# Encoder layer on one core: lone items of the FFN-up stage with P4 ahead of P3, P5 read from PSUM by VectorE, and the piece's low part moved forward

## The chip, the cores and the metric

One core of a Trainium2 chip. The metric is the device time of the whole program in microseconds; the lower the better. Engines: TensorE (PE), VectorE (DVE), ScalarE (ACT), GpSimd (POOL) and SyncE (SP, which only issues DMAs here).

## The reference

A hybrid encoder layer for two groups of tokens (256 and 1024, handled as T = 1280 columns), width 1024: attention and mLSTM branches, a merge, and then a gated FFN of width 2816, which is where the change lies:

```
a, gate = jnp.split(h2 @ w_ffn_up, 2, axis=-1)
a = centred_depthwise_conv(a, ffn_conv_w, ffn_conv_b)
f = jax.nn.gelu(a, approximate=True) * gate
x = x + rmsnorm(f @ w_ffn_down, post_ffn_norm)
```

All is float32.

## The kernel before

Each float32 matrix product is made of three matmuls on a split of both operands in a high and a low part: high x high, high x low, low x high. For a weight block, ScalarE rounds the raw block to its high part and GpSimd (or VectorE) subtracts it from the raw block for the low part.

The FFN's upward projection is done in 22 tiles of 128 output rows, each with a value half (a) and a gate half. The first 6 (FRONT) are computed plainly for the first part of the columns. The other work is in 22 "items" (ITEMS). An item multiplies a 2x2 block matrix of weights by a 2x2 block matrix of activations with seven products instead of eight (Strassen's scheme in Winograd's form): P1 = A11 B11, P5 = S1 T1, P6 = S2 T2, P2 = A12 B21, P7 = S3 T3, P3 = S4 B22, P4 = A22 T4, where S1 to S4 are sums of the four weight blocks and T1 to T4 sums of the activations. A product here is 12 matmuls: 4 tiles deep, three each. It is summed in a PSUM bank: P1 and P2 in one bank (P2 on top of P1), P6 and P7 in one, P5 and P3 in one, P4 alone (BANK_OF, L136). Columns come in two chunks c of 640 and 644 tokens (c = 0 and 1), each of two halves of 320 or 322.

Items 0 to 15 (BOTH = 16) do both chunks. Items 16 to 21 do the second chunk only, since the first was done by FRONT. These are the "lone items". Items 16 to 20 also have the list PIECES_LONE (L119): a piece of the operand for the downward projection that comes after is loaded from DRAM (f_scratch), split by ScalarE (piece_hi, L1803, tile "side", instruction at L1808) and by VectorE (piece_lo, L3035, instruction at L3039). Items 16, 18 and 20 have a piece of 512 columns, 17 and 19 one of 1024.

Every engine runs its queue in the order of the code, and engines wait for each other by counting semaphores. What each does for a lone item i:

- TensorE (loop at L3821): P1, P5, P6, P2, P7, P3, P4 in this order. The hi parts run first (L3285, L3286), then the four matmuls with the low part of the weights (L3289). bank_ready (L3762) makes each product wait until the bank it writes or adds to has been read: P1 for ScalarE's reading of P2 of the item before; P5 for VectorE's of P3; P6 for P7; P4 for P4; P2 for P1 copied out; P7 for VectorE's reading of P6; P3 for ScalarE's copy of P5.
- ScalarE (loop at L1818): copies P5 to kept_products (L1826), high parts of A11, S1, S3, S2 of item i + 1 (L1790), copies P2 to a_s (L1847), high parts of A12, A22 (L1790), the piece's high part (L1808), the convolution's middle tap (middle_tap, L1675, instruction at L1678), which waits for P3's sum on VectorE, high part of S4, the copy of P1 of item i + 1 (L1816), and the gelu (L1682, instruction at L1685), which waits for the outer taps.
- VectorE (loop at L3092): P6 + P1 to kept_products (L3098); block_sums(i + 1) (L2927: S1 at L2937, S2 at L2939, S3 at L2940); low part of A11 (L3090); P7 is added (L3118); the P5 copy plus that sum (L3122); P3 plus the P6 sum to a_s (L3128), the rest of the convolution's input; S4 (last_block_sum, L2942, instruction at L2947), which waits for P3 because it overwrites S4's raw block; the piece's low part (L3039); the two outer taps (outer_taps, L2899: L2903 and L2906, in front of which it waits for the middle tap); P4 is added (L3139); the gate times gelu in two halves (L3148, L3149), after the gelu.
- GpSimd (item_lo, L1531, instruction at L1543): low parts of S1, S3, S2, A12, A22, S4 of item i + 1, two instructions each. In front of S2 it waits for all four block sums, S4 included (L1538, L1539).
- SyncE stores the result to f_scratch, loads the next pieces and the next weight units; a unit's slot is free once P2 or P4 of its item is done.

product_done, item_act and item_dve (L233 to L253) count at which value of the semaphores g_done, g_act and g_dve a step of an item is over. Item 21, the last, has no piece in this list and leads into the downward projection.

## Time and profile before

| what | us |
|---|---|
| median of 3 runs | 2381.99 |
| lowest, highest of the 3 | 2381.91, 11978.82 |
| the profiled execution | 2382.38 |
| its span in the profile | 2380.6 |
| TensorE busy | 2344.0 |
| VectorE busy | 1549.6 |
| GpSimd busy | 1279.2 |
| ScalarE busy | 908.5 |

The span is what the profile covers, from the first instruction to the last; the profiled execution's own time is 1.8 us longer. Rows in order of time give the start in us from the span's start, the duration, the engine, the line, what is written and read, the shape, and in brackets how long the engine had been idle before it and what released it. Two VectorE instructions may overlap by some hundredths of a microsecond; the second starts before the first is through. The lone items lie between 2010 and 2088 us. The granted clock of TensorE there is 1.00 of its 2.4 GHz.

### The profile page before, as it was taken

Reading aid. Unit: us, or ns where it says so; the run is one execution under the profiler, and the core shown is the slowest. Engines: PE = TensorE matmul, PEld = TensorE weight load, DVE = VectorE, ACT = ScalarE, POOL = GpSimd, SP = SyncE. Lnnn points to the kernel's source line nnn. Section 1 sums busy time; section 2 is a strip of 40 time slices with the busy share of each in tenths; the row PEclk is TensorE's granted clock in tenths of the full one; section 3 lists DMA queues with packets and bytes.
Section 4 is the critical chain, followed back from the end, with each engine's and each line's share of the span. In section 5 each row is a group of like instructions: output and inputs, shape, how many; then the busy total and the mean of one; then the engine's idle time right before and its main releaser. Section 6 shows DMA issues by size and latency. Waiting matters only on the chain.

```text
span 2380.6 us, 37146 instructions
## 1 busy us (share of the span) xinstructions
PE 2344.0 (98%) x13738; PEld 2121.9 (89%) x13738; DVE 1549.6 (65%) x2698; ACT 908.5 (38%) x1861; POOL 1279.2 (54%) x1556
## 2 busy tenths in 40 slices
PE   7999999999999999999999999999999999999998
PEld 6888888888888888888888899999999999989886
DVE  6734467545674547755786643999777787966447
ACT  5212443224442244324644112554433334542433
POOL 3365522555225641346452548797455555976676
PEclk9999999999999999999999999999999999999999
DMA  3133211331113211223354443332444434488873
GB/s 139 52 104 94 70 37 27 109 95 50 39 38 107 93 52 32 76 74 126 126 167 157 142 150 120 126 115 89 154 146 140 156 129 146 138 268 281 286 230 120
DMA packets 186956, 285.66 MB, mean 120 GB/s; under 512 B 14344, under 2 KB 126824, under 8 KB 186776
## 3 DMA queue, kind: packets, MB, share of 16 engines
q1 hardware_dynamic: 139320, 241.99, 30.7%
q10 hardware_dynamic: 47456, 41.31, 6.0%
q8 instruction: 109, 1.79, 0.3%
q14 instruction: 71, 0.58, 0.1%
HBM read 203.48 MB, written 79.68 MB: 119 GB/s over the span
## 4 chain that ended last, share of the span: by engine, by line
PE 87%; DVE 5%; DVEq 3%; DMA 2%; ACT 1%; POOL 1%; issue 1%; SPq 0%; ACTq 0%
PE ps L3274 15%; PE ps L3276 15%; PE ps L3275 15%; PE ps L3829 3%; PE ps L3831 3%; PE ps L3830 3%; PE ps L3341 3%; PE ps L3339 3%; PE ps L3340 3%; PE ps L3285 3%; PE ps L3289 3%; PE ps L3286 3%; PE ps L3538 2%; PE ps L3446 2%; PE ps L3558 2%; PE ps L3572 1%
## 5 line engine op out<-in xcount | busy, mean ns | idle before, releaser
L3274 PE MATMUL ps<-ht_h,unit_h 128*128 128x512 f32 (+1 forms) x1408 | 504.1, 358 | 1.2 <-POOL unit_l L1395 0.8
L3276 PE MATMUL ps<-ht_h,unit_l 128*128 128x512 f32 (+1 forms) x1408 | 498.8, 354 | 0.0
L3275 PE MATMUL ps<-ht_l,unit_h 128*128 128x512 f32 (+1 forms) x1408 | 498.5, 354 | 0.0
L1374 POOL TENSOR_TENSOR unit_h<-unit_raw,colt 128x256 fp32r<-128x256 f32 x320 | 209.4, 684 | 274.7 <-DMA unit_raw<-w 274.4
L3274 PEld LDWEIGHTS ps<-ht_h,unit_h 128*128 128x128 f32 x1408 | 266.4, 189 | 37.5 <-POOL unit_l L1395 2.0
L3276 PEld LDWEIGHTS ps<-ht_h,unit_l 128*128 128x128 f32 x1408 | 266.1, 189 | 37.2
L3275 PEld LDWEIGHTS ps<-ht_l,unit_h 128*128 128x128 f32 x1408 | 266.4, 189 | 35.1 <-issue 0.2
L1378 POOL TENSOR_TENSOR unit_l<-unit_raw,unit_h 128x256 fp32r<-128x256 f32 x320 | 245.5, 798 | 11.7 <-issue 0.4
L1543 POOL TENSOR_TENSOR unit_l<-unit_raw,unit_h 128x256 fp32r<-128x256 f32 x164 | 157.3, 984 | 91.8 <-DVE unit_raw L2940 91.8
L1543 POOL TENSOR_TENSOR sum_l<-sum_raw,sum_h 128x256 fp32r<-128x256 f32 x132 | 137.5, 1061 | 93.8 <-DVE sum_raw L2947 79.0
L1464 POOL TENSOR_TENSOR v_high<-v_raw,colt 128x256 fp32r<-128x256 f32 x40 | 27.0, 675 | 230.8 <-DVE o_st L2455 230.8
L2268 ACT ACTIVATE prob<-prob,small 128x384 f32<-128x384 f32 (+1 forms) x160 | 89.8, 563 | 113.1 <-DVE small L2657 113.1
L1583 POOL TENSOR_TENSOR block_l<-block_raw,block_h 128x256 fp32r<-128x256 f32 x120 | 107.2, 931 | 47.0 <-ACT block_h L1896 47.0
L3285 PE MATMUL ps<-operands,unit_h 128*128 128x320 f32 (+1 forms) x420 | 125.5, 311 | 4.2 <-DVE kept_products L3098 3.2
L3286 PE MATMUL ps<-operands,unit_h 128*128 128x320 f32 (+1 forms) x420 | 124.9, 309 | 0.0
L3339 PE MATMUL ps<-unit_h,ht_h 128*128 128x512 f32 x312 | 123.3, 395 | 0.0
L2644 DVE SCALAR_TENSOR_TENSOR prob<-absrel,slope,ps 128x384 f32<-128x384 f32 (+1 forms) x160 | 79.0, 556 | 67.8 <-PE ps L3558 38.6
L3341 PE MATMUL ps<-unit_h,ht_l 128*128 128x512 f32 x312 | 121.7, 390 | 0.0
L3340 PE MATMUL ps<-unit_l,ht_h 128*128 128x512 f32 x312 | 121.6, 390 | 0.0
L3039 DVE TENSOR_TENSOR side<-side_raw,side 128x1536 fp32r<-128x1536 f32 (+2 forms) x40 | 64.6, 1647 | 56.3 <-ACT side L1808 56.1
L3274 PE MATMUL ps<-operands,unit_h 128*128 128x322 f32 (+1 forms) x320 | 99.8, 312 | 0.3
L1574 POOL TENSOR_TENSOR down_l<-down_raw,down_h 128x256 fp32r<-128x256 f32 x88 | 82.6, 973 | 32.4 <-DVE s_stage L3078 20.9
(412 smaller groups left out, 6507.5 us busy)
## 6 DMA issues: line engine op xcount, KB each, us to landing
unit_raw<-w SPq DMA_DIRECT2D x149, 512.0 KB, 3.9
bw<-exponent_rows_scratch ACTq DMA_DIRECT2D x40, 256.0 KB, 3.6
down_raw<-wdn SPq DMA_DIRECT2D x24, 384.0 KB, 4.5
side_raw<-side_sum_scratch SPq DMA_DIRECT2D x24, 384.0 KB, 6.2
block_raw<-weight_sum_scratch SPq DMA_DIRECT2D x16, 576.0 KB, 4.3
gate_scratch<-g_st SPq DMA_DIRECT2D x28, 256.0 KB, 3.4
stage<-f_scratch SPq DMA_DIRECT2D x28, 256.0 KB, 3.0
side_sum_scratch<-stage SPq DMA_DIRECT2D x14, 512.0 KB, 2.9
```

The costliest lines, as they stand in the source:

```text
L1374: nc.gpsimd.tensor_tensor(unit_h[:, slot, k:k + 2], unit_raw[:, slot, k:k + 2], one_col.unsqueeze(2).to_broadcast([P, 2, P]), ALU.mult)
L1378: last = nc.gpsimd.tensor_tensor(unit_l[:, slot, k:k + 2], unit_raw[:, slot, k:k + 2], unit_h[:, slot, k:k + 2].bitcast(F32), ALU.subtract)
L1543: last = nc.gpsimd.tensor_tensor(lo[:, k:k + 2], raw[:, k:k + 2], hi[:, k:k + 2].bitcast(F32), ALU.subtract)
L1583: last = nc.gpsimd.tensor_tensor(blk_l[n][:, a:b], blk_raw[n][:, a:b], blk_h[n][:, a:b].bitcast(F32), ALU.subtract)
L3274: mm(out_ap, wh, hi(k + k_first), start=first and k == 0, stop=False, skip_group_check=skip)
L3275: mm(out_ap, wh, lo(k + k_first), start=False, stop=False, skip_group_check=skip)
L3276: ins = mm(out_ap, wl, hi(k + k_first), start=False, stop=last and k == kts - 1, skip_group_check=skip)
L3285: mm(out_ap, unit[0](k), hi(k), start=first and k == 0, stop=False, skip_group_check=skip)
L3286: mm(out_ap, unit[0](k), lo(k), start=False, stop=False, skip_group_check=skip)
L3339: mm(ps[:, bank, :], ht_h[:, k, t], unit_h[:, 0:4, k], start=k == 0, stop=False)
L3340: mm(ps[:, bank, :], ht_h[:, k, t], unit_l[:, 0:4, k], start=False, stop=False)
L3341: ins = mm(ps[:, bank, :], ht_l[:, k, t], unit_h[:, 0:4, k], start=False, stop=k == KT - 1)
```

## The change

It concerns items 16 to 20 (a new function lone(i)); items 0 to 15 and item 21 keep their order. In a lone item:

- TensorE runs P4 sixth and P3 seventh.
- ScalarE no longer copies P5. VectorE reads P5 from PSUM and adds the P7 sum in one instruction. P3, which writes the same bank, waits for that instruction.
- VectorE's order behind P7's sum is now: P5, the piece's low part, P4, P3, the last block sum, the outer taps, the gate.
- The counts (item_act, item_dve, by_vector, by_scalar) follow.

```diff
-PRODUCTS_LONE = ["P1", "P5", "P6", "P2", "P7", "P3", "P4"]
+PRODUCTS_LONE = ["P1", "P5", "P6", "P2", "P7", "P4", "P3"]
+PRODUCTS_LAST = ["P1", "P5", "P6", "P2", "P7", "P3", "P4"]
...
+def lone(i):
+
+    return BOTH <= i < ITEMS - 1
...
 def products_of(i):
-    return PRODUCTS if i < BOTH else PRODUCTS_LONE
+    return PRODUCTS if i < BOTH else PRODUCTS_LONE if lone(i) else PRODUCTS_LAST
...
-                for c in cs:
+                for c in cs if not lone(i) else ():
                     act.wait_ge(g_done, product_done(i, "P5", c))
                     nc.scalar.activation(kept_of(i, 2, c), ps[:, BANK_OF["P5"] + c, 0:SIDE[c]], ACT.Copy).then_inc(g_act, 1)
...
+                def first_half(c):
+
                     dve.wait_ge(g_done, product_done(i, "P3", c))
                     if i:
                         dve.wait_ge(c_cv, conv_of(i - 1, c) + 1)
                     out = a_s[0][:, 322:642] if c == 0 else a_s[1][:, SIDE[1]:W1]
                     V.tensor_tensor(out, ps[:, BANK_OF["P3"] + c, 0:SIDE[c]], kept_of(i, 1, c), ALU.add).then_inc(g_dve, 1)
-                if i + 1 < ITEMS:
+
+                def fourth(c):
+
+                    dve.wait_ge(g_done, product_done(i, "P4", c))
+                    V.tensor_tensor(kept_of(i, 0, c), ps[:, BANK_OF["P4"] + c, 0:SIDE[c]], kept_of(i, 0, c), ALU.add).then_inc(g_dve, 1)
+
+                dve.drain()
+                if lone(i):
+                    dve.wait_ge(g_done, product_done(i, "P5", 1))
+                    V.tensor_tensor(kept_of(i, 2, 1), ps[:, BANK_OF["P5"] + 1, 0:SIDE[1]], kept_of(i, 0, 1), ALU.add).then_inc(g_dve, 1)
+                    for n in PIECES_LONE[i - BOTH]:
+                        piece_lo(n)
+                    fourth(1)
+                    first_half(1)
                     last_block_sum(i + 1)
-                for n in PIECES_LONE.get(i - BOTH, ()) if i < ITEMS - 1 else PIECES_LAST[1]:
-                    piece_lo(n)
+                else:
...
+                elif lone(i):
+                    pe.wait_ge(g_dve, item_dve(i, 4, c))
                 else:
                     pe.wait_ge(g_act, item_act(i, 1, c))
```

VectorE in item 16, before, from the sum of P7 to the first gate product; sum_raw_151 is S4, side_1_157 the piece, a_s_154 the convolution's input, cv_156 its output:

```order
L3118 TENSOR_TENSOR kept_products<-ps,kept_products 128x322 [waits product_done]
L3122 TENSOR_TENSOR kept_products<-kept_products 128x322 [waits product_read_by_scalar]
L3128 TENSOR_TENSOR a_s_154<-ps,kept_products 128x322 [waits c_conv,product_done]
L2947 TENSOR_TENSOR sum_raw_151<-unit_raw,sum_raw_150 128x512 [waits product_done]
L3039 TENSOR_TENSOR side_1_157<-side_raw_1_182,side_1_157 128x512 [waits side_hi]
L2903 SCALAR_TENSOR_TENSOR cv_156<-a_s_154,colt,cv_156 128x641 [waits c_middle_tap]
L2906 SCALAR_TENSOR_TENSOR cv_156<-a_s_154,colt,cv_156 128x641
L3139 TENSOR_TENSOR kept_products<-ps,kept_products 128x322 [waits product_done]
L3148 TENSOR_TENSOR cv_156<-cv_156,kept_products 128x319 [waits c_gelu]
```

And in the changed kernel (its line numbers are other ones; L3139 there is P4's sum as well, by chance):

```order
L3127 TENSOR_TENSOR kept_products<-ps,kept_products 128x322 [waits product_done]
L3144 TENSOR_TENSOR kept_products<-ps,kept_products 128x322 [waits product_done]
L3048 TENSOR_TENSOR side_1_157<-side_raw_1_182,side_1_157 128x512 [waits side_hi]
L3139 TENSOR_TENSOR kept_products<-ps,kept_products 128x322 [waits product_done]
L3134 TENSOR_TENSOR a_s_154<-ps,kept_products 128x322 [waits c_conv,product_done]
L2956 TENSOR_TENSOR sum_raw_151<-unit_raw,sum_raw_150 128x512 [waits product_done]
L2912 SCALAR_TENSOR_TENSOR cv_156<-a_s_154,colt,cv_156 128x641 [waits c_middle_tap]
L2915 SCALAR_TENSOR_TENSOR cv_156<-a_s_154,colt,cv_156 128x641
L3175 TENSOR_TENSOR cv_156<-cv_156,kept_products 128x319 [waits c_gelu]
```

The second row was a sum of two SBUF inputs and now has one in PSUM; the piece's part comes third instead of fifth, P4's sum fourth instead of eighth, and P3's sum and S4's stand behind both.

TensorE in item 16 before, at the joint of the sixth and seventh product; sum_h_145 and sum_l_148 are S4's parts (P3), unit_h a part of A22 (P4):

```order
L3289 MATMUL ps<-operands_123,sum_l_148 128x322 [waits w_blocks_lo]
L3289 MATMUL ps<-operands_123,sum_l_148 128x322 x3
L3285 MATMUL ps<-operands_123,unit_h 128x322 [waits product_read_by_vector,w_blocks_hi]
L3286 MATMUL ps<-operands_123,unit_h 128x322
L3285 MATMUL ps<-operands_123,unit_h 128x322
```

The same place in the changed kernel:

```order
L3316 MATMUL ps<-operands_123,unit_l 128x322 [waits w_blocks_lo]
L3316 MATMUL ps<-operands_123,unit_l 128x322 x3
L3312 MATMUL ps<-operands_123,sum_h_145 128x322 [waits product_read_by_vector,w_blocks_hi]
L3313 MATMUL ps<-operands_123,sum_h_145 128x322
L3312 MATMUL ps<-operands_123,sum_h_145 128x322
```

P3 and P4 have changed places, and P3's first matmul waits for a reading by VectorE where it waited for one by ScalarE.

## Rows read from the trace of the kernel before

**Rows 1.** Busy time of each engine over the whole span (page, part 1)
```profile
PE 2344.0 (98%) x13738; PEld 2121.9 (89%) x13738; DVE 1549.6 (65%) x2698; ACT 908.5 (38%) x1861; POOL 1279.2 (54%) x1556
```

**Rows 2.** Items 16, 18, 19, sum: stretch, length, busy us of PE, PEld, DVE, ACT, POOL
```profile
2014.98:2027.57 12.59, 12.59 (x87) 12.59 (x86) 11.57 (x16) 7.26 (x13) 9.31 (x10) 1.00 0.58 186
...
2041.42:2054.73 13.31, 12.66 (x84) 12.48 (x84) 12.30 (x15) 7.14 (x13) 12.08 (x13) 1.00 0.49 164
2054.73:2068.57 13.84, 12.78 (x85) 12.48 (x84) 12.73 (x15) 7.46 (x13) 12.61 (x13) 1.00 0.51 156
...
sum 66.91, PE 64.28 PEld 63.34 DVE 61.66 ACT 37.58 POOL 58.71; mean PE 12.86 PEld 12.67 DVE 12.33 ACT 7.52 POOL 11.74
```

**Rows 3.** TensorE's waits in the lone items: engine line waited for: us, times, longest
```profile
PE ps L3285 <- DVE kept_products L3098: 3.2, 4, 1.1
PE ps L3285 <- ACT kept_products L1816: 1.0, 1, 1.0
```

**Rows 4.** TensorE: first matmul of P7, item 18 (start, us, operation, idle before it)
```profile
2042.07 0.39 PE L3285 MATMUL ps<-operands,unit_h 128*128 128x322 f32 x1 [0.93 <-DVE kept_products L3098]
```

**Rows 5.** VectorE in order of time, item 18, piece of 512 columns
```profile
2041.42 0.49 DVE L3098 TENSOR_TENSOR kept_products<-ps,kept_products 128x322 f32<-128x322 f32 x1 [0.16 <-issue]
...
2045.52 0.49 DVE L3118 TENSOR_TENSOR kept_products<-ps,kept_products 128x322 f32<-128x322 f32 x1
2046.10 0.98 DVE L3122 TENSOR_TENSOR kept_products<-kept_products 128x322 f32<-128x322 f32 x1
2047.00 0.48 DVE L3128 TENSOR_TENSOR a_s<-ps,kept_products 128x322 f32<-128x322 f32 x1
2047.58 0.69 DVE L2947 TENSOR_TENSOR sum_raw<-unit_raw,sum_raw 128x512 f32<-128x512 f32 x1
2048.18 1.23 DVE L3039 TENSOR_TENSOR side<-side_raw,side 128x512 fp32r<-128x512 f32 x1
2049.34 1.36 DVE L2903 SCALAR_TENSOR_TENSOR cv<-a_s,colt,cv 128x641 f32<-128x641 f32 x1
...
2051.91 0.48 DVE L3139 TENSOR_TENSOR kept_products<-ps,kept_products 128x322 f32<-128x322 f32 x1
2052.79 0.83 DVE L3148 TENSOR_TENSOR cv<-cv,kept_products 128x319 f32<-128x319 f32 x1 [0.41 <-ACT cv L1685]
```

**Rows 6.** VectorE, item 19, piece of 1024 columns
```profile
2061.68 1.58 DVE L3039 TENSOR_TENSOR side<-side_raw,side 128x1024 fp32r<-128x1024 f32 x1
2063.19 1.36 DVE L2903 SCALAR_TENSOR_TENSOR cv<-a_s,colt,cv 128x641 f32<-128x641 f32 x1
```

**Rows 7.** ScalarE in order of time, items 18, 19 and 21
```profile
2044.86 0.63 ACT L1790 ACTIVATE unit_h<-unit_raw 128x512 fp32r<-128x512 f32 x1 [1.12 <-DVE unit_raw L2940]
...
2047.28 0.62 ACT L1808 ACTIVATE side<-side_raw 128x512 fp32r<-128x512 f32 x1
...
2060.61 1.05 ACT L1808 ACTIVATE side<-side_raw 128x1024 fp32r<-128x1024 f32 x1
...
2086.96 0.93 ACT L1678 ACTIVATE cv<-a_s,colt 128x641 f32<-128x641 f32 x1 [2.60 <-DVE a_s L3128]
```

**Rows 8.** VectorE, the first half's sum of item 21, and a gate product of item 15
```profile
2014.34 0.48 DVE L3149 TENSOR_TENSOR cv<-cv,kept_products 128x322 f32<-128x322 f32 x1
...
2086.38 0.49 DVE L3128 TENSOR_TENSOR a_s<-ps,kept_products 128x322 f32<-128x322 f32 x1
```

**Rows 9.** Chain of waits, TensorE, end of P2 and P7 of item 16
```profile
2015.59 0.59 PE ps L3289 x4
...
2017.37 0.60 PE ps L3289 x4
```

**Rows 10.** GpSimd in order of time, before item 16 and in item 18
```profile
2005.71 2.59 POOL L1543 TENSOR_TENSOR sum_l<-sum_raw,sum_h 128x256 fp32r<-128x256 f32 x2 [5.98 <-DVE sum_raw L2947]
...
2048.83 2.46 POOL L1543 TENSOR_TENSOR sum_l<-sum_raw,sum_h 128x256 fp32r<-128x256 f32 x2
```

**Rows 11.** TensorE's waits from 2088 us to the end
```profile
PE ps L3829 <- POOL down_l L1574: 1.9, 2, 1.6
```

More of the change, by code:

```diff
@@ L246, in item_act @@
     cs = item_chunks(i)
-    return 3 * sum(len(item_chunks(n)) for n in range(i)) + step * len(cs) + cs.index(c) + 1
+    step -= lone(i) and step > 1
+    return sum((2 if lone(n) else 3) * len(item_chunks(n)) for n in range(i)) + step * len(cs) + cs.index(c) + 1
 def item_dve(i, step, c):
     cs = item_chunks(i)
-    return 4 * sum(len(item_chunks(n)) for n in range(i)) + step * len(cs) + cs.index(c) + 1
+    if lone(i):
+        step = (0, 1, 4, 3, 2)[step]
+    return sum((5 if lone(n) else 4) * len(item_chunks(n)) for n in range(i)) + step * len(cs) + cs.index(c) + 1
 def kept_read(i, c):
@@ L301, in by_vector @@
 def by_vector(*key):
-    return 4 * sum(len(item_chunks(n)) for n in range(ITEMS)) + VECTOR.index(key) + 1
+    return sum((5 if lone(n) else 4) * len(item_chunks(n)) for n in range(ITEMS)) + VECTOR.index(key) + 1
 def by_scalar(p):
-    return 3 * sum(len(item_chunks(n)) for n in range(ITEMS)) + p + 1
+    return sum((2 if lone(n) else 3) * len(item_chunks(n)) for n in range(ITEMS)) + p + 1
 def piece_hi_done(n):
@@ L3128, in _ @@
                     V.tensor_tensor(out, ps[:, BANK_OF["P3"] + c, 0:SIDE[c]], kept_of(i, 1, c), ALU.add).then_inc(g_dve, 1)
-                if i + 1 < ITEMS:
-                    last_block_sum(i + 1)
-                for n in PIECES_LONE.get(i - BOTH, ()) if i < ITEMS - 1 else PIECES_LAST[1]:
-                    piece_lo(n)
+                def fourth(c):
+                    dve.wait_ge(g_done, product_done(i, "P4", c))
+                    V.tensor_tensor(kept_of(i, 0, c), ps[:, BANK_OF["P4"] + c, 0:SIDE[c]], kept_of(i, 0, c), ALU.add).then_inc(g_dve, 1)
+                dve.drain()
+                if lone(i):
+                    dve.wait_ge(g_done, product_done(i, "P5", 1))
[4 more added lines that the diff above has]
+                    first_half(1)
+                    last_block_sum(i + 1)
+                else:
+                    for c in cs:
+                        dve.wait_ge(g_act, item_act(i, 1, c))
+                        V.tensor_tensor(kept_of(i, 2, c), kept_of(i, 2, c), kept_of(i, 0, c), ALU.add)
+                    for c in cs:
+                        first_half(c)
+                    if i + 1 < ITEMS:
+                        last_block_sum(i + 1)
+                    if i == ITEMS - 1:
+                        for n in PIECES_LAST[1]:
+                            piece_lo(n)
                 for c in cs:
@@ L3136, in _ @@
                     stage_sums(ROUNDS_AT[(i, 1)], 0, ROUND_KEYS.index((i, 1)) + 1)
-                for c in cs:
-                    dve.wait_ge(g_done, product_done(i, "P4", c))
-                    V.tensor_tensor(kept_of(i, 0, c), ps[:, BANK_OF["P4"] + c, 0:SIDE[c]], kept_of(i, 0, c), ALU.add).then_inc(g_dve, 1)
+                for c in cs if not lone(i) else ():
+                    fourth(c)
                 dve.drain()
```

5 lines of the change are left out of this document (removed).

## The prediction

> **What bounds the kernel now.** First the page. TensorE is busy 2344.0 us of a span of 2380.6 [rows 1], so only some 37 us of the span are open to anything but fewer matmuls, and this change keeps every matmul. It touches five lone items (16 to 20), so next I cut the trace into stretches that run from one start of L3098 (VectorE takes P6) to the next. They last 12.59, 13.85, 13.31, 13.84 and 13.32 us, 66.91 together [rows 2] (the second and the last stretch are not printed, since they repeat the fourth and the third). A product of 12 matmuls takes TensorE 1.78 us: the last four of P2 start at 2015.59, those of P7 at 2017.37 [rows 9]. Seven make 12.5 us. So TensorE does not set the length of a lone item; what does is seen in its waits. From 2010 to 2088 us it waits four times, 3.2 us in all, for L3098, and once, 1.0 us, for ScalarE's copy of P1 [rows 3]. The four stand before P7, whose first matmul then takes 0.39 us where the others come 0.15 us apart [rows 4]. L3098 follows the gate products of the item before without a gap worth the name (0.16 us), and VectorE has 61.66 of 66.91 us busy [rows 2, 5]. A lone item is therefore as long as one round of VectorE's queue. That round is what the change rewrites, and the reader should look there and not at ScalarE, whose 37.58 us leave it half idle.
>
> **How the round runs now** (item 18, times from its L3098 at 2041.42): S3's high part on ScalarE starts at 3.44, P7 is taken at 4.10, L3122 (sum of the P5 copy) at 4.68 for 0.98 us, L3128 (P3) at 5.58, the last block sum at 6.16, the low part of a piece (L3039) at 6.76, the taps at 7.92, P4 (L3139) at 10.49, the first gate product at 11.37, the next L3098 at 13.31 [rows 2, 5]. Two of these are tied to other engines. L3039 needs the high part of its piece, which ends on ScalarE at 6.48 (item 18, 512 columns) and, from item 19's L3098 at 2054.73, at 6.93 (1024 columns), where L3039 starts right behind it at 6.95 [rows 6, 7]. The gate product waits 0.41 us for ScalarE's gelu although L3139 already fills 0.48 us of that gap [rows 5].
>
> **The change, part by part.**
> The P5 copy on ScalarE goes: five of them, on an engine that is idle before S3's high part for 1.12 us because it waits for VectorE [rows 7]. Worth nothing: the next ScalarE work starts when VectorE has its sums.
>
> L3122 with both inputs in SBUF, 0.98 us, becomes a sum that reads PSUM. Sums of 322 columns with one input in PSUM take 0.49 us [rows 5, 8], so 0.49 us less each, 2.4 us over five. It stands at 4.68 to 5.17.
>
> TensorE now runs P4 before P3, and P3 waits for that sum (same bank). P7 starts 0.65 after L3098 and ends at 0.65 + 0.24 + 1.78 = 2.67, P4 at 4.45; P3 starts at 5.17 + 0.15 = 5.32 and ends at 5.32 + 0.24 + 1.78 = 7.34. TensorE stands still for 0.87 us there, hidden as long as it later waits for L3098 anyway.
>
> The piece's low part is moved ahead of P4 and P3. VectorE is free for it at 5.17, but ScalarE still has S3, S2, P2, A12 and A22 to do before the piece, none of which moves. So VectorE's queue stands until 6.48 (or 6.93). Before, L3122, L3128 and the block sum lay in that time. Queued behind it are P4, P3, the block sum and the taps.
>
> L3139 leaves the gap before the gate product, where it cost nothing, and stands ahead of P3, where it costs 0.40 us: its 0.48 us less the 0.08 by which neighbours overlap (L3122 takes 0.98 us and L3128 starts 0.90 behind its start).
>
> The taps come last. They need ScalarE's middle tap, which needs P3's sum. In item 21 that sum starts at 2086.38 and the middle tap ends at 2086.96 + 0.93 = 2087.89 [rows 7, 8], so the taps start at least 1.54 us (with the 0.03 us of a hand-over) behind the start of P3's sum. The block sum (to 1.27 us behind it) lies under that. Before, L3039 covered it.
>
> Sum for a 512 piece: 6.50 (piece) + 1.16 (its time now, 6.76 to 7.92) = 7.66 P4; + 0.40 = 8.06 P3, whose product is there since 7.34; + 1.54 = 9.60 taps, against 7.92: 1.68 us later. For a 1024 piece: 6.95 + 1.51 = 8.46; + 0.40 + 1.54 = 10.40 against 8.46: 1.94 later. From the taps to the next L3098 nothing changes (5.39 us, bound by gelu). Three items of the first kind (16, 18, 20) and two of the second: 3 x 1.68 + 2 x 1.94 = 8.92 us. I use item 18's increment for item 16 too.
>
> One part is unmeasured: how fast L3039 is when GpSimd is not reading beside it. GpSimd does the low part of S2 only after the last block sum (L1538 to L1539); it once stood 5.98 us for it [rows 10]. That sum now comes at 8.6 or later, and GpSimd is through with S1 and S3 at 7.41 (it starts S2 there, 2048.83). So for part of L3039 it is quiet. L2947, as wide as the small piece, gave way to the next instruction after 0.60 us [rows 5], against 1.16 for L3039. Bounds per item: 0 and 0.56 us less. I take the half, 0.28, because GpSimd is active for about half of the instruction: 5 x 0.28 = 1.4. Total 8.9 - 1.4 = 7.5 us; ends 6.1 and 8.9.
>
> After the lone items TensorE waits 1.9 us for GpSimd's low parts from 2088 us on [rows 11], and that GpSimd work hangs on the same items. The delay passes through whole. The profiled execution took 2382.38 us, so 2389.9 by it; it stands 0.39 above the median of 2381.99, so the forecast is 2389.5.
>
> **A rule that speaks against the change.** A product of 322 columns with both inputs in SBUF takes 0.48 us at its fastest [rows 8], a sum with one input in PSUM 0.49 [rows 5]. The Trainium skill, "VectorE: DVE Perf Modes", in its section on the TRN2 errata, gives PSUM sources a fixed cost of 120 cycles against 58 for SBUF, 65 ns more at 0.96 GHz, which would speak against the change. By that the sum would be 0.3 us higher, an estimate from the page; the rows show 0.01 us of it, so the sum stays.
>
> **Rivals.**
> Faster: GpSimd's reads are what stretches VectorE's instructions with two SBUF inputs (L3122 0.98 us against 0.48 for the same width [rows 5, 8]). If the new pauses move GpSimd's work away from VectorE's, they shrink: item 16, whose first part has GpSimd quiet, runs 12.59 us, 0.72 less than item 18 of the same piece size [rows 2]; the two gate products and the first tap would give some 0.35 each (L3148 with 0.83 us against 0.48 [rows 5, 8]), and L3039 the other 0.28. Per item that is 1.50 - 0.28 - 0.72 - 1.05 = -0.55, over five -2.7: 2379.3. It decides if GpSimd ends an item's lows before the next L3098. Against it: GpSimd is busy 58.71 of 66.91 us [rows 2] and gets a pause of its own at S2, so its tail lies in the next round as before. The Trainium skill's "SBUF — State Buffer" (Who interferes with whom) says that a VectorE instruction with two SBUF inputs and a GpSimd one that reads SBUF block each other whole, and that one with a single SBUF input does not; rows 5 and 8 fit.
>
> No change: the delay is made up behind the items, by transfers that were late there and are now early, or piece and order cost only what TensorE's shorter stalls give back. The 1.9 us of waits after 2088 and the 4.2 us before could cover some: 2382 to 2385. Against it: those loads are released by the same products.
>
> Slower still: GpSimd's low part of S2, now released at 9.2 to 9.9 us, reaches TensorE late. With 2.46 us for S2 [rows 10] and as much for A12, A12's is there at 14.8 at the latest; P2's last four matmuls end 0.6 us behind it, at 15.4, while that item's P7 starts at 16.1 (a 1024 round of 15.5, and 0.65). It decides when these 0.7 us are used up; with 1 us more per item the time is 2382 + 7.5 + 5 = 2394.5.
>
> **How the numbers follow.** Forecast 0.74, faster 0.08, no change 0.1, slower still 0.08. The range 2382.5 to 2394.0 leaves out the faster rival and most of the last. A measurement of this kernel tells about 2%, 48 us, from no change; none of the cases comes near it, all lie within: 0.98, with 0.01 on either side for what I have not seen.
>
> **What would show it.** VectorE idle before the piece's low part, released by ScalarE's high part of it, for 1.2 to 1.8 us in each lone item; stretches of some 14.0, 15.5, 14.7, 15.5 and 14.7 us; the taps 1.5 behind P3's sum with a wait for ScalarE; TensorE waiting about 0.9 us before P3 and 1 or more before P7. It is wrong if L3039 starts before 6.3, if the five stretches sum to under 70 us, or if the delay at 2082 us is not there at the end.

## The result, and the profile after it

| | before | changed |
|---|---|---|
| median of 11 runs each on the same chip, us | 2381.91 | 2388.22 |
| lowest and highest of them, us | 2380.88 to 11978.82 | 2386.86 to 2390.48 |
| span of the profiled execution, us | 2380.6 | 2386.2 |

The 11978.82 us is a single disturbed run, which the comparison leaves out. The ratio of the times is 1.0026, with a 95% interval of 1.0017 to 1.0034. The change costs 6.3 us (4.0 to 8.1 by the interval). That is far less than 2%, but it is not chance. 7.5 us were forecast.

The page's first part, of the changed kernel:

```profile
PE 2345.3 (98%) x13738; PEld 2121.2 (89%) x13738; DVE 1543.2 (65%) x2698; ACT 906.8 (38%) x1856; POOL 1273.7 (53%) x1556
```

Every engine but TensorE has less to do than before [rows 1]: VectorE 6.4 us, GpSimd 5.5, ScalarE 1.7. The kernel is slower all the same, since the engines now stand for each other for longer than the work that went. Where the time came from is read from the same cut as [rows 2]: from one start of P6's sum on VectorE (now L3107) to the next, items 16 to 20, with length, busy us of PE, PEld, DVE, ACT and POOL, granted clock, DMA share and GB/s.

```profile
2015.55:2029.10 13.55, 13.55 (x93) 13.39 (x91) 10.27 (x15) 6.70 (x12) 8.69 (x10) 1.00 0.51 173
2029.10:2044.41 15.31, 13.35 (x85) 12.49 (x84) 11.88 (x15) 7.13 (x12) 10.94 (x13) 1.00 0.44 142
2044.41:2058.78 14.37, 12.85 (x84) 12.46 (x84) 11.37 (x15) 6.70 (x12) 10.92 (x13) 1.00 0.46 152
2058.78:2074.08 15.30, 13.32 (x85) 12.48 (x84) 11.86 (x15) 7.13 (x12) 10.94 (x13) 1.00 0.42 141
2074.08:2088.45 14.37, 12.85 (x84) 12.46 (x84) 11.36 (x15) 8.16 (x15) 10.92 (x13) 1.00 0.26 79
sum 72.90, PE 65.92 PEld 63.29 DVE 56.73 ACT 35.82 POOL 52.40; mean PE 13.18 PEld 12.66 DVE 11.35 ACT 7.16 POOL 10.48
```

72.90 us against 66.91: the five lone items lengthen by 5.99 us, which is the 6.3 of the medians within its interval. VectorE is busy 4.93 us less in them (61.66 to 56.73) while they last 5.99 longer: it stands for 10.9 us that it did not stand before. Its waits from 2010 to 2092 us (waiting line, what it waited for: us, times, longest) say for whom:

```profile
DVE side L3048 <- ACT side L1817: 7.5, 5, 1.8
DVE cv L3175 <- ACT cv L1694: 4.0, 5, 0.8
DVE cv L2912 <- ACT cv L1687: 1.6, 5, 0.5
```

All three are waits for ScalarE: for the high part of a piece (7.5 us, new), for gelu ahead of the first gate product (4.0 in five, so 0.8 each, against 0.41 in [rows 5]) and for the middle tap ahead of the outer taps (1.6, new). VectorE in order of time, item 18, which answers to [rows 5]:

```profile
2044.41 0.49 DVE L3107 TENSOR_TENSOR kept_products<-ps,kept_products 128x322 f32<-128x322 f32 x1 [0.16 <-issue]
...
2049.10 0.49 DVE L3144 TENSOR_TENSOR kept_products<-ps,kept_products 128x322 f32<-128x322 f32 x1
2050.92 0.73 DVE L3048 TENSOR_TENSOR side<-side_raw,side 128x512 fp32r<-128x512 f32 x1 [1.33 <-ACT side L1817]
2051.57 0.48 DVE L3139 TENSOR_TENSOR kept_products<-ps,kept_products 128x322 f32<-128x322 f32 x1
2051.98 0.48 DVE L3134 TENSOR_TENSOR a_s<-ps,kept_products 128x322 f32<-128x322 f32 x1
2052.55 0.69 DVE L2956 TENSOR_TENSOR sum_raw<-unit_raw,sum_raw 128x512 f32<-128x512 f32 x1
2053.50 1.24 DVE L2912 SCALAR_TENSOR_TENSOR cv<-a_s,colt,cv 128x641 f32<-128x641 f32 x1 [0.26 <-ACT cv L1687]
...
2056.84 0.83 DVE L3175 TENSOR_TENSOR cv<-cv,kept_products 128x319 f32<-128x319 f32 x1 [0.81 <-ACT cv L1694]
```

Counted from L3107 at 2044.41: P7 at 4.10 and P5's sum at 4.69 as forecast, the piece at 6.51 behind a wait of 1.33, P4 at 7.16, P3 at 7.57, the block sum at 8.14, the taps at 9.09 where they stood at 7.92, and the gate product behind 0.81 us for gelu. The piece (L3048) now hands over after 0.65 us; in [rows 5] it took 1.16. GpSimd in the same stretch shows why:

```profile
2047.90 1.81 POOL L1552 TENSOR_TENSOR sum_l<-sum_raw,sum_h 128x256 fp32r<-128x256 f32 x2 [1.23 <-DVE unit_raw L2949]
2049.67 1.43 POOL L1552 TENSOR_TENSOR unit_l<-unit_raw,unit_h 128x256 fp32r<-128x256 f32 x2
2053.32 2.02 POOL L1552 TENSOR_TENSOR sum_l<-sum_raw,sum_h 128x256 fp32r<-128x256 f32 x2 [2.22 <-DVE sum_raw L2956]
```

It is through with S1 and S3 at 2051.10, 0.18 us after the piece started, and then stands 2.22 us for the block sum L2956, which had moved behind the piece. Before, its low part of S3 took 2.18 us and it went into S2 without a pause (2048.83 [rows 10]), right beside the piece:

```profile
2046.69 2.18 POOL L1543 TENSOR_TENSOR unit_l<-unit_raw,unit_h 128x256 fp32r<-128x256 f32 x2
```

TensorE, the first matmuls of P7 and of P3 in item 18, and its waits from 2010 to 2088 us, against [rows 3, 4]:

```profile
2045.05 0.39 PE L3312 MATMUL ps<-operands,unit_h 128*128 128x322 f32 x1 [1.18 <-DVE kept_products L3107]
...
2049.74 0.39 PE L3312 MATMUL ps<-operands,sum_h 128*128 128x322 f32 x1 [0.88 <-DVE kept_products L3144]
```

```profile
PE ps L3312 <- DVE kept_products L3144: 3.5, 4, 0.9
PE ps L3312 <- DVE kept_products L3107: 3.5, 4, 1.2
```

P3 starts at 5.33, behind a stop of 0.88 us for L3144, the sum that reads P5's bank. That wait is new, 3.5 us in four items (17 to 20). The one for P6's sum before P7 is still there. The window ends ahead of item 21's, a wait of 0.57 us at 2089.09; from item 18 to item 21 these waits are 3.5 us where they were 3.2, and item 17 has a new one of 0.54.

Item 17 has a piece of 1024 columns. It starts 6.95 us after P6's sum (2036.05 less 2029.10), as forecast, behind a wait of 1.76, and the next instruction, L3139, starts 1.14 us later:

```profile
2036.05 1.23 DVE L3048 TENSOR_TENSOR side<-side_raw,side 128x1024 fp32r<-128x1024 f32 x1 [1.76 <-ACT side L1817]
2037.19 0.49 DVE L3139 TENSOR_TENSOR kept_products<-ps,kept_products 128x322 f32<-128x322 f32 x1
```

### The profile page after: what moved, and what is told of

Read it like the earlier page. It is cut to its first block, busy times and chain, and to the rows that moved or that the text cites. A ratio compares the mean times of both kernels' runs of the same rounds, so it can differ in the third digit from the quotient of the medians.

```text
span 2386.2 us, 37141 instructions
## 1 busy us (share of the span) xinstructions
PE 2345.3 (98%) x13738; PEld 2121.2 (89%) x13738; DVE 1543.2 (65%) x2698; ACT 906.8 (38%) x1856; POOL 1273.7 (53%) x1556
## 4 chain that ended last, share of the span: by engine, by line
PE 86%; DVE 6%; DVEq 3%; DMA 2%; ACT 1%; issue 1%; POOL 1%; SPq 0%; ACTq 0%; POOLq 0%
PE ps L3301 15%; PE ps L3303 15%; PE ps L3302 15%; PE ps L3858 3%; PE ps L3860 3%; PE ps L3859 3%; PE ps L3368 3%; PE ps L3366 3%; PE ps L3367 3%; PE ps L3312 3%; PE ps L3316 3%; PE ps L3313 3%; PE ps L3565 2%; PE ps L3473 2%; PE ps L3585 2%
## 5 line engine op out<-in xcount | busy, mean ns | idle before, releaser
L3048 DVE TENSOR_TENSOR side<-side_raw,side 128x1536 fp32r<-128x1536 f32 (+2 forms) x40 | 63.0, 1606 | 63.3 <-ACT side L1817 63.3
```

## The experiments

The expectations name their theories. WAIT is the forecast's own: VectorE's queue stands for the piece's high part on ScalarE. ORDER says that the time is lost because P3 is product seven instead of six, so that its sum cannot come earlier whatever stands in front of it. SOURCE says that it is the sum's new source that costs, because TensorE may not write P3 before VectorE has read P5, while the copy on ScalarE freed that bank early. After the first four runs TWO LATE THINGS says that both limits, the piece and P3, are there and hide each other. Wherever "the sum of the stretches" is told, it is the five stretches from P6's sum to P6's sum, as above: 66.91 before, 72.90 changed. It is sharper than a span, since the start of the lone items differs by up to 2.0 us from one trace to another (2014.77 to 2016.75). The ratios are to the kernel before on the same chip.

**The piece back behind the block sum.** Edit to the changed kernel:

```diff
-                    for n in PIECES_LONE[i - BOTH]:
-                        piece_lo(n)
                     fourth(1)
                     first_half(1)
                     last_block_sum(i + 1)
+                    for n in PIECES_LONE[i - BOTH]:
+                        piece_lo(n)
```

> The changed kernel with the piece's low part put back behind the last block sum; all else as changed. The five stretches from P6's sum to the next one measure 72.9 us in the changed kernel and 66.9 before; the times are 2388.2 and 2381.9. Theory WAIT: the time is lost because VectorE's queue stands for the piece's high part on ScalarE with P4, P3 and the taps behind it. Then this gives most of it back: stretches near 67 to 68, time near 2383. Theory ORDER: it is lost because P3 comes last and waits for P5's reading, so its sum cannot start before 7.39 us after P6's sum, whatever is put in front of it; the piece only filled a gap. Then block sum at 7.97, piece at 8.57, taps at 9.7 (512) and 10.1 (1024) against 9.09 and 10.02: stretches 73.5 to 75.5, time 2389 to 2391.

Measured: 2388.77 us, ratio to before 1.0030 (1.0018 to 1.0043); stretches 13.78, 15.10, 14.57, 15.11, 14.59, together 73.15. VectorE's waits (all lone items), then VectorE in item 18:

```profile
DVE a_s L3134 <- PE ps L3316: 8.5, 5, 1.8
```

```profile
2051.49 0.49 DVE L3134 TENSOR_TENSOR a_s<-ps,kept_products 128x322 f32<-128x322 f32 x1 [1.80 <-PE ps L3316]
...
2052.68 0.68 DVE L3048 TENSOR_TENSOR side<-side_raw,side 128x512 fp32r<-128x512 f32 x1
```

The wait for the piece is gone and a wait for P3 of about the same size, 1.80 us, stands in its place. So the piece was put into a hole that was there anyway, and moving it is not what costs. WAIT alone (67 to 68) falls, although it was the forecast's account of the loss. The sum is a little below what was expected, because here too the piece was short: it handed over after 0.60 us, and GpSimd, which had stood for the block sum, started 0.16 us behind it (2052.84).

**The order of the products alone.** Edit to the kernel before (the copy and its sum stay):

```diff
-PRODUCTS_LONE = ["P1", "P5", "P6", "P2", "P7", "P3", "P4"]
+PRODUCTS_LONE = ["P1", "P5", "P6", "P2", "P7", "P4", "P3"]
+PRODUCTS_LAST = ["P1", "P5", "P6", "P2", "P7", "P3", "P4"]
...
-    return PRODUCTS if i < BOTH else PRODUCTS_LONE
+    return PRODUCTS if i < BOTH else PRODUCTS_LONE if i < ITEMS - 1 else PRODUCTS_LAST
```

> The kernel before with one edit: TensorE runs P4 before P3 in items 16 to 20; ScalarE copies P5 as before, VectorE's order as before (P4's sum last). Theory ORDER: P3 is done one product later, at 6.23 us after P6's sum where VectorE came for it at 5.58, so everything behind comes 0.70 later in each item: stretches 66.9 + 3.5 = 70.4, time 2385.4, and VectorE shows a wait for P3 of about 0.6 to 0.7. Theory WAIT: nothing changes, 66.9 and 2382, since the piece still stands behind the block sum.

Measured: 2384.13 us, ratio 1.0009 (1.0000 to 1.0019); sum of the stretches 68.71. VectorE in item 18 around P3's sum:

```profile
2049.17 0.49 DVE L3129 TENSOR_TENSOR a_s<-ps,kept_products 128x322 f32<-128x322 f32 x1 [0.62 <-PE ps L3290]
2049.75 0.69 DVE L2948 TENSOR_TENSOR sum_raw<-unit_raw,sum_raw 128x512 f32<-128x512 f32 x1
2050.36 0.68 DVE L3040 TENSOR_TENSOR side<-side_raw,side 128x512 fp32r<-128x512 f32 x1
2050.97 1.36 DVE L2904 SCALAR_TENSOR_TENSOR cv<-a_s,colt,cv 128x641 f32<-128x641 f32 x1
```

The wait for P3 is there with its 0.62 us, but only 1.80 us of the 3.5 expected come of it. What gives the rest back is again the piece, L3040, which now hands over after 0.61 us: items 17 to 20 grow by only 0.15 us each (to 14.00 and 13.46). Item 16, whose piece was as quick before, grows by 1.20 (13.79), behind a wait for P3 of 1.78. Against the run before this one, which differs in the source and in where P4 is added, it is 4.44 us better, all of it in items 17 to 20: P3 starts behind P4's last matmul here and behind VectorE's reading of P5 there. P4's new place hardly counts in that difference, since VectorE stands 1.80 us behind P4's sum there. So ORDER alone doesn't explain the 6 us; in this arrangement the source has a share, and a larger one than the order.

**The source alone, the products in their old order.** Edits to the changed kernel:

```diff
-PRODUCTS_LONE = ["P1", "P5", "P6", "P2", "P7", "P4", "P3"]
+PRODUCTS_LONE = ["P1", "P5", "P6", "P2", "P7", "P3", "P4"]
...
-        step = (0, 1, 4, 3, 2)[step]
+        step = (0, 1, 3, 4, 2)[step]
...
-                    for n in PIECES_LONE[i - BOTH]:
-                        piece_lo(n)
-                    fourth(1)
                     first_half(1)
                     last_block_sum(i + 1)
+                    for n in PIECES_LONE[i - BOTH]:
+                        piece_lo(n)
...
-                for c in cs if not lone(i) else ():
+                for c in cs:
                     fourth(c)
```

> The kernel before with P5 read from PSUM by VectorE (no copy on ScalarE), but P3 sixth and P4 seventh, P4's sum and the piece where they stood before. So far: order alone gave stretches of 68.71 us (before 66.91), all parts together 72.90, with the piece put back 73.15. Theory TWO LATE THINGS: P3 cannot start before VectorE has read P5 behind P7 (5.32 us after P6's sum), so P3's sum comes at 7.4 whether P3 is sixth or seventh, and that alone makes the whole loss: stretches 73.2, time 2388.5, VectorE waiting some 2.2 us per item for P3. Rival ORDER: the loss comes from P3 being last, so with P3 sixth it is gone: 66 to 67, time 2382 or less.

Measured: 2392.41 us (four runs, 2389.47 to 2398.38), ratio 1.0047 (1.0033 to 1.0060); stretches 13.73, 15.13, 16.07, 15.07, 15.99, together 75.99, 2.8 us over the expectation. The waits of VectorE and TensorE in the lone items:

```profile
DVE a_s L3134 <- PE ps L3315: 13.9, 5, 3.6
PE ps L3311 <- DVE kept_products L3144: 9.9, 5, 2.4
```

With P3 as product six TensorE has nothing else to run while VectorE comes round to P5: it stops up to 2.42 us, and VectorE then stops 3.60 us for the product. So ORDER, which had 66 to 67 here, falls as the whole cause: P3 is late with the old order too. That P4 stands between them is what keeps TensorE's wait short in the changed kernel: given the new source, the new order is the better one, by 2.8 us (75.99 against 73.15 in the kernel with the piece back). What the expectation lacked is in the item's matmuls and in two windows around them:

```profile
2050.55 0.47 PE L3311 MATMUL ps<-operands,sum_h 128*128 128x322 f32 x1 [2.42 <-DVE kept_products L3144]
2050.81 0.47 PE L3312 MATMUL ps<-operands,sum_h 128*128 128x322 f32 x1
...
2053.77 0.47 PE L3311 MATMUL ps<-operands,unit_h 128*128 128x322 f32 x1
```

```profile
2047.00:2050.50 3.50, 1.13 (x8) 0.87 (x6) 3.22 (x5) 2.38 (x5) 2.27 (x4) 1.00 0.96 325
2050.50:2054.10 3.60, 3.55 (x14) 3.58 (x15) 0.09 (x1) 1.19 (x3) 1.38 (x3) 0.53 0.11 46
```

Behind the stop of 2.42 us the granted clock is 0.53 for 3.6 us, near the lower of its two levels (1.2 of 2.4 GHz), and the matmuls come 0.27 us apart instead of 0.15: the twelve of P3 take 3.22 us (2050.55 to P4's first at 2053.77) instead of 1.78. That is 1.4 us in this item; in the fifth stretch, as long (15.99), TensorE stops 2.37 us and the clock is 0.69 from 2083 to 2086 us. Two such items make the 2.8 us. The other three stretches, where the clock stayed at 1.00, are the same to 0.05 us as with the piece back (13.73, 15.13, 15.07 against 13.78, 15.10, 15.11), so the lower clock is all that the new order saves.

**The changed kernel with the copy kept.** ScalarE copies P5 as before, VectorE's sum reads the copy, TensorE waits for the copy; the order and the piece are those of the change. Core of the edit (the counts of the semaphores follow):

```diff
-                for c in cs if not lone(i) else ():
+                for c in cs:
...
-                    dve.wait_ge(g_done, product_done(i, "P5", 1))
-                    V.tensor_tensor(kept_of(i, 2, 1), ps[:, BANK_OF["P5"] + 1, 0:SIDE[1]], kept_of(i, 0, 1), ALU.add).then_inc(g_dve, 1)
+                    dve.wait_ge(g_act, item_act(i, 1, 1))
+                    V.tensor_tensor(kept_of(i, 2, 1), kept_of(i, 2, 1), kept_of(i, 0, 1), ALU.add)
...
-                elif lone(i):
-                    pe.wait_ge(g_dve, item_dve(i, 4, c))
```

> The changed kernel with P5 copied by ScalarE again and the sum of two SBUF inputs (0.98 us) in place of the one out of PSUM; product order and piece as changed. Theory WAIT and theory ORDER in my forecast's form (VectorE waits for the piece's high part until 6.5 or 6.9 either way): nothing changes, stretches 72.9, time 2388; TensorE's wait before P3 of 0.88 is gone, its wait before P7 0.9 longer, VectorE's wait for the piece shorter by 0.4 to 0.5. Rival SOURCE: P3's wait for VectorE's reading is what costs; then stretches fall by 0.5 to 1 us each, to 68 to 70.

Measured: 2388.61 us, ratio 1.0028 (1.0017 to 1.0039); sum of the stretches 73.60. VectorE in item 18:

```profile
2049.68 0.97 DVE L3143 TENSOR_TENSOR kept_products<-kept_products 128x322 f32<-128x322 f32 x1
2051.50 0.99 DVE L3047 TENSOR_TENSOR side<-side_raw,side 128x512 fp32r<-128x512 f32 x1 [0.85 <-ACT side L1816]
```

P3 is free of VectorE's reading, and nothing is won. The piece's high part on ScalarE holds VectorE as before: from the start of P5's sum to the piece it is 1.82 us in both, only that 0.97 of it is the sum itself (as L3122 in [rows 5]) and 0.85 the wait. The piece then hands over after 0.92 instead of 0.65. Within this order, then, the new source is not the loss; it is 0.70 us better than the copy, and SOURCE (68 to 70) falls for the change as it stands. Here the limits hide each other: with the source removed, the piece holds the round.

**The high part earlier.** The order on ScalarE in items 17 to 20, changed kernel:

```diff
-                    item_hi(i + 1, BLOCKS[:4])
+                    item_hi(i + 1, BLOCKS[:1])
+                    if BOTH < i < ITEMS - 1:
+                        for n in PIECES_LONE[i - BOTH]:
+                            piece_hi(n)
+                    item_hi(i + 1, BLOCKS[1:4])
...
-                for n in PIECES_LONE.get(i - BOTH, ()) if i < ITEMS - 1 else PIECES_LAST[1]:
+                for n in (PIECES_LONE[0] if i == BOTH else ()) if i < ITEMS - 1 else PIECES_LAST[1]:
```

> The changed kernel with ScalarE doing the piece's high part earlier in items 17 to 20, between the high parts of A11 and S1, where it stands 3.2 us idle; item 16 as changed (its piece has just landed). VectorE then no longer waits 1.33 (512) or 1.76 (1024) us for it. Theory WAIT: the whole wait comes back, 2 x 1.33 + 2 x 1.76 = 6.2: stretches 66.7, time 2382. Theory ORDER: P3 is done at 7.34 at the earliest, so a 512 item gains 0.17 and a 1024 item about 1.1: stretches 70.4, time 2385.7, and the wait for the piece is replaced by one for P3.

Measured: 2385.72 us, ratio 1.0016 (1.0007 to 1.0026); stretches 13.54, 14.19, 14.20, 14.21, 14.21, together 70.35. VectorE in item 18:

```profile
2047.93 0.75 DVE L3052 TENSOR_TENSOR side<-side_raw,side 128x512 fp32r<-128x512 f32 x1
2048.61 0.48 DVE L3143 TENSOR_TENSOR kept_products<-ps,kept_products 128x322 f32<-128x322 f32 x1
2050.22 0.49 DVE L3138 TENSOR_TENSOR a_s<-ps,kept_products 128x322 f32<-128x322 f32 x1 [1.13 <-PE ps L3320]
```

With the piece's operand early, the second limit shows: VectorE stops 1.13 us for P3, as ORDER had it, and the 1024 items lose the part by which they were longer. 2.55 us come back in the stretches. ORDER's number (70.4) came out, WAIT's (66.7) did not, and with the first experiment this shows that both limits are there and that the later of the two sets the round.

**Both limits off.** The edits of the last two together:

> The changed kernel with two edits together: ScalarE copies P5 again (alone: stretches 73.60, no gain over 72.90) and the piece's high part early (alone: 70.35). Theory TWO LATE THINGS (P3's product at 7.34 and the piece at 6.5 or 6.9 stand in for each other; each alone hides the other's removal): P3 is done at 6.23, so now VectorE's own work decides: P4's sum 6.3 to 7.1, P3's sum 6.7 to 7.5, stretches 69.0 to 70.2, time 2384.5 to 2385.5. Rival ADDITIVE: what each edit gave alone, summed, 71.05, time 2386.5.

Measured: 2386.37 us, ratio 1.0016 (1.0007 to 1.0026); sum of the stretches 70.59, 3.68 above before. VectorE in item 18:

```profile
2050.84 0.47 DVE L3137 TENSOR_TENSOR a_s<-ps,kept_products 128x322 f32<-128x322 f32 x1
```

P3's sum starts 7.13 us after P6's (at 2043.71), without a wait, as TWO LATE THINGS had it (6.7 to 7.5). The waits for the piece and for P3 are gone but in item 16 (0.9 us for its piece, whose high part this edit leaves in place). What is left of a steady item, 13.93 instead of 13.31 (512) and 14.48 instead of 13.85 (1024), is VectorE's own queue: P4 ahead of P3 for 0.40 us instead of in the gap before the gate product, and 0.26 for the middle tap. Four steady items make 2.48 of the 3.68, item 16 the other 1.20. The sum is no better than with the high part early alone (70.35), and it lies between the two expectations (69.0 to 70.2, and 71.05), so neither number fits; the time is the one that ADDITIVE gave (2386.5), which the noise does not tell from 2385.5. The step behind TWO LATE THINGS is seen; its sum was too low.

**P6's sum in the gap.** The kernel before takes P6 for the next item ahead of the gate products, in the gap for gelu, so that TensorE need not wait for L3098:

```diff
-            for i in range(ITEMS):
-                cs = item_chunks(i)
-                dve.drain()
+            def sixth(i, cs):
+
                 for c in cs:
...
+            for i in range(ITEMS):
+                cs = item_chunks(i)
+                dve.drain()
+                if i <= BOTH:
+                    sixth(i, cs)
...
+                if BOTH <= i < ITEMS - 1:
+                    sixth(i + 1, item_chunks(i + 1))
                 dve.drain()
```

> The kernel before with one move: VectorE takes P6 of the next item ahead of the gate products of this one (items 17 to 21), in the 0.41 us in which it waits for gelu, where it stood behind them. Theory ROUND (a lone item is one round of VectorE's queue): each of four rounds loses about 0.5 us, the first may wait up to 1.2 us for P6; the start of P7 of item 21 comes 1 to 3 us earlier, TensorE's waits for P6's sum (3.2 us in all) go, time 2379 to 2381, the first version faster than before. Rival: TensorE or GpSimd sets the round as soon as VectorE is shorter, or the earlier sum waits for P6 each time: time within 0.5 us of 2382.

Measured: 2382.47 us, ratio 1.0002 (0.9993 to 1.0011): no change beyond the noise. VectorE around the gap behind item 17, and TensorE's waits in the lone items:

```profile
2041.55 0.48 DVE L3097 TENSOR_TENSOR kept_products<-ps,kept_products 128x322 f32<-128x322 f32 x1
2042.12 0.75 DVE L3155 TENSOR_TENSOR cv<-cv,kept_products 128x319 f32<-128x319 f32 x1
...
2046.04 1.21 DVE L2940 TENSOR_TENSOR unit_raw<-unit_raw 128x512 f32<-128x512 f32 x1
```

```profile
PE ps L3296 <- POOL sum_l L1543: 1.6, 5, 0.4
```

The gap is filled, and the waits of TensorE for P6's sum [rows 3] are gone; waits for GpSimd's low parts (1.6 us) have come, and L2940 takes 1.21 us where it took 0.68, since GpSimd now reads beside it. A round measured from L3097 to L3097 lasts 13.21 and 13.66 us, 0.1 to 0.2 less than [rows 2], where 0.5 was expected of VectorE as the only limit. So in the kernel before, VectorE's queue was not the bound by itself: GpSimd, with 12.6 us of work in a round of 13.8 [rows 2], takes most of a gain on VectorE back, by stretching its instructions and by handing over low parts late. Which of the two counts for more is not shown.

**The same in the changed kernel with the high part early:**

> The changed kernel with both repairs: the piece's high part early on ScalarE (that gave stretches of 70.35, time 2385.7) and P6 of the next item taken ahead of the gate, where VectorE waits 0.81 us for gelu. Theory ROUND: 0.5 to 0.6 us less in each of four or five rounds: time 2383 to 2383.5, still not below before, since P3 cannot be taken before 7.34. Rival: the gap is filled but P3's wait takes it back: 2385.7 unchanged.

Measured: 2385.95 us, ratio 1.0016 (1.0007 to 1.0025), the same as without P6's sum in the gap. VectorE waits up to 1.3 us for P6 now, and TensorE longer before P3:

```profile
DVE kept_products L3110 <- PE ps L3327: 5.0, 4, 1.3
PE ps L3323 <- DVE kept_products L3153: 6.2, 4, 1.7
```

The round of 14.24 us is now one loop of two legs: 6.21 us on VectorE from P6's sum to P5's reading (2042.52 to 2048.73), and 8.03 from there, through P3 and the next P1, P5 and P6 on TensorE, to the next P6's sum (2056.76). P6's sum cannot come earlier than this loop lets it.

**P5 read at the head of the round.** If the reading of P5 is the lock, it should stand where P5 is long done: right behind P6's sum. The product order is the old one and the piece stands behind the block sum (neither is printed), so the kernel answers to the one with the source alone; P7's bank is read twice:

```diff
+            def fifth(i):
+                dve.wait_ge(g_done, product_done(i, "P5", 1))
+                dve.wait_ge(g_act, item_act(i, 0, 1))
+                V.tensor_tensor(kept_of(i, 2, 1), ps[:, BANK_OF["P5"] + 1, 0:SIDE[1]], kept_of(i, 0, 1), ALU.add).then_inc(g_dve, 1)
...
+                if lone(i):
+                    fifth(i)
...
+                    if lone(i):
+                        V.tensor_tensor(kept_of(i, 2, 1), ps[:, BANK_OF["P7"] + 1, 0:SIDE[1]], kept_of(i, 2, 1), ALU.add)
```

> P5 is read from PSUM without ScalarE's copy, as in the change, but at once: VectorE adds P1 to it right behind P6's sum, and reads P7's bank a second time to complete it (two PSUM sums of 0.49 in place of one SBUF sum of 0.98). P3 sixth, P4 last, the piece behind the block sum, as before. The kernel that reads P5 only behind P7 had stretches of 75.99 us and 2392.4. Theory PLACE (P3's wait for the reading is the loss, not the reading): P3 never waits, stretches 66 to 67, time 2381 to 2382. Rival SOURCE (reading PSUM on VectorE or losing ScalarE's copy costs by itself): still 70 or more, 2385 or more.

Measured: 2381.27 us (2380.30 to 2382.54) against 2382.84 for the kernel before on the same chip, ratio 0.9992 (0.9983 to 1.0001); stretches 12.56, 13.57, 13.03, 13.57, 13.03, together 65.76. The copy is gone here as well, and the sum reads PSUM as in the change, yet the stretches are 7.1 us shorter than the changed kernel's and 1.15 shorter than before. Against the kernel with the source alone (75.99), which differs only in the place of the reading and in that P7's bank is read once, they are 10.2 shorter, some 2.9 of it by the clock that fell there in two items. VectorE in item 18:

```profile
2042.01 0.49 DVE L3105 TENSOR_TENSOR kept_products<-ps,kept_products 128x322 f32<-128x322 f32 x1
2042.41 0.85 DVE L2946 TENSOR_TENSOR sum_raw<-unit_raw 128x512 f32<-128x512 f32 x1
...
2046.12 0.48 DVE L3137 TENSOR_TENSOR kept_products<-ps,kept_products 128x322 f32<-128x322 f32 x1
2046.76 0.49 DVE L3144 TENSOR_TENSOR a_s<-ps,kept_products 128x322 f32<-128x322 f32 x1 [0.16 <-issue]
```

In items 17 to 20 P3's sum follows with no more than 0.16 us before it, released by nothing outside VectorE (in item 16 it waits 0.27 us for P3). The place of the reading, not the reading, was the price. The gain is real in the stretches; in the time its interval still holds 1.

**P5's sum in the gap for gelu.** From the last kernel, `fifth(i + 1)` is moved ahead of the gate products:

```diff
-                if lone(i):
+                if i == BOTH:
                     fifth(i)
...
+                if lone(i) and lone(i + 1):
+                    fifth(i + 1)
                 dve.drain()
```

> As the version that reads P5 at once, but in items 17 to 20 that first sum stands in the item before, in the 0.41 us in which VectorE waits for gelu. Theory ROUND: VectorE's round is 0.4 to 0.5 us shorter in each of five items and P6's sum, which releases the block sums and GpSimd, keeps its place: stretches 64.8 to 65.8, time 2380 to 2381, below before. Rival: GpSimd, which took back the gain of the earlier P6 sum (TensorE then waited for low parts of S3), or gelu, now sets the round: 66.5 or more, 2381.5 or more.

Measured: 2381.69 us, ratio 0.9996 (0.9987 to 1.0005); sum of the stretches 65.75, the last kernel's to 0.01 us. That lies in the range that ROUND gave (64.8 to 65.8), but only because the last kernel was better than expected: the 0.4 to 0.5 us per round that ROUND promised did not come. VectorE in item 18:

```profile
2040.88 0.49 DVE L3113 TENSOR_TENSOR kept_products<-ps,kept_products 128x322 f32<-128x322 f32 x1 [0.16 <-issue]
2041.29 1.25 DVE L2946 TENSOR_TENSOR sum_raw<-unit_raw 128x512 f32<-128x512 f32 x1
```

The 0.40 us saved ahead of it go at once: L2946 takes 1.25 us here and 0.85 in the last kernel, where the PSUM sum ahead of it gave GpSimd time for its own reading. From P6's sum to the instruction behind L2946 both take 1.75 us (2040.88 to 2042.63 here, 2041.60 to 2043.35 there).

## Why the prediction was right, point by point

- **The bound.** The round from P6's sum to P6's sum held as the measure: it starts behind the gate products as before (0.16 us), and what the stretches grew by came out at the end within a microsecond. In the changed kernel it is a chain through several engines rather than VectorE's work: VectorE is busy 56.73 of 72.90 us. For the kernel before, "as long as one round of VectorE's queue" was too strong, as 0.48 us of work moved into its gap for gelu shortened the rounds by only 0.1 to 0.2.
- **The steps of the round.** Forecast and measured, from P6's sum of item 18: P5's sum 4.68 and 4.69, P3's first matmul 5.32 and 5.33, the piece 6.50 and 6.51, TensorE's stop before P3 0.87 and 0.88, the wait for the piece 1.2 to 1.8 and 1.33 (512) to 1.76 (1024), P3's sum to the taps 1.54 and 1.52. P4 and P3 came 0.41 apart against 0.40.
- **The term that was mis-sized** is the piece's time beside GpSimd: 1.16 less 0.28. It was 0.65 us, so 0.51 less, near the 0.56 that was given as the bound. The half did not follow from its own figures: with GpSimd at S3 until 7.41 it would have read for 0.91 of the 1.16 us of a 512 piece (6.50 to 7.66) and for 0.46 of the 1.51 of a 1024 one. GpSimd was through at 6.69, since its low part of S3 ran while VectorE stood and took 1.43 us (2.18 before, beside a VectorE at work). For the 1024 piece it was 1.14 against 1.51, so 0.37. Over the five that is 3 x 0.23 + 2 x 0.09 = 0.9 us.
- **The rest** of the 1.5 us by which the stretches stayed under 7.5: the taps hand over in 1.32 us where they took 1.44 (L2912 at 2053.50, L2915 at 2054.82; before, 2049.34 and 2050.78), 0.1 us in each of items 17 to 20 (why is not shown: GpSimd was at S2 beside both); and item 16, to which item 18's increment was given, grew by 0.96 instead of 1.06 (12.59 to 13.55).
- **The delay reaches the end.** 5.99 us in the stretches, 5.6 in the span, 6.3 in the medians, so "no change" fell. TensorE still waits 1.6 us for the down phase's low parts (1.9 before). That the delay passes whole is not shown to the last microsecond: from P6's sum of item 21 to the end it is 297.75 us against 298.71, and in the traces whose queue is alike at that point this part varies from 297.38 to 299.47. "Slower still" fell as well: S2's low part was done at 10.93 (2055.34), early enough.
- **"Faster"** had its mechanism right, that standing GpSimd frees VectorE, but it was worth 0.5 to 0.6 us an item (piece and first tap) and not the 2.1 that it needed.
- **Signs.** TensorE waited about 0.9 us before P3, as forecast, but "1 or more before P7" came in items 18 and 20 only (1.18); in items 17, 19 and 21 it was 0.54 to 0.57.
- **What the prediction did not say** is that two limits lay almost together. It had P3 done at 7.34 and used at 8.06, and treated it as covered. In item 18 the sum came at 7.57, and with the high part early, where only P3 holds it, at 7.39: the piece was the later limit by 0.18 us. Take the piece away from its place and P3 holds the round just as long (73.15 against 72.90); free P3 alone and nothing comes back, advance the piece's high part alone and 2.55 us do. Built up from before, the stretches grow by 1.80 us for the order of the products, by 4.44 for the reading of P5 in place with P4 ahead of P3, and shrink by 0.25 for the piece in the hole. So the forecast's time was near and its wait was there, but the wait was not needed for the loss: without the piece's move, to which it gave most of the time, the number would have been the same within 0.3 us.

The Trainium skill, "SBUF — State Buffer" (Who interferes with whom), says that a VectorE instruction with two SBUF inputs contends with a GpSimd instruction that reads SBUF. The runs agree: the same 512 columns of the piece take 1.16 us to the next instruction with GpSimd reading and 0.65 where GpSimd's last instruction ended 0.18 us into them. Where GpSimd started 0.16 us after the piece, the piece took 0.60 as well, and the GpSimd pair 2.40 us (2.02 in the changed kernel, where it starts when the piece is done): the price fell on the engine that came second.

The steady rounds with P5 read first are 0.28 us shorter than before although no wait of VectorE's went. In item 18 P3's sum starts 5.16 us after P6's instead of 5.58, since the sum of two SBUF inputs (0.90 us to the next) is gone; the block sum takes 0.17 of it back, and the taps start 0.30 earlier (7.62, 7.92 before). What stays open is whether the 1.6 us by which that kernel's median lies under that of before are a gain, since its interval reaches 1.0001.

## What to carry to other kernels

A copy that frees a PSUM bank does two jobs. When it is dropped for a reading in place, ask not what the copy cost but when the reading comes: here, with the products in their old order, the reading in place made the stretches 9.1 us longer at one place in the queue (75.99 against 66.91) and no longer at another (65.76). When a wait is found, look for the next limit behind it before pricing its removal, and take a duration under contention for what it is. Here the piece shrank from 1.16 to 0.65 us when GpSimd's work no longer fell on it, which is most of why the delay cost 5.99 us and not the 8.92 that undiminished durations add up to.

## What the hardware showed that was not expected

- In the kernel with the source alone a stop of TensorE for 2.42 us was followed by 3.6 us at a granted clock of 0.53, with matmuls 0.27 us apart instead of 0.15, and one of 2.37 us by matmuls as slow. Stops of 1.48 to 1.87 us in its other items, and up to 1.7 us in the lone items of the other kernels, left the clock at 1.00.
- One VectorE instruction with a PSUM input put ahead of one with two SBUF inputs, in the kernel with P5 read at the head, took 0.49 us and shortened the second from 1.25 to 0.85; the one behind both started 1.75 us after P6's sum with it and without it, so it was free.
